# The order of first loads, K's weight split and the final stores in a hybrid GLA / sliding-window layer with a convolutional FFN

## Chip, cores and metric

One Trainium2 chip, all 8 cores. The metric is the device time of one execution in microseconds, that of the slowest core. The cores share no data while they run: each has 256 of the 2048 tokens and writes its own rows of the output.

## What is computed

The reference is one layer on `x` (1 x 2048 x 1024, float32), cut here to what matters:

```
h = rms_norm(x, norm1_w)
z = h @ w_in           # columns: g_q g_k (256 each), g_v g_r (512 each), g_low (16), s_q (512), s_k s_v (128 each)
gk = log_sigmoid(g_low @ gla_gk_w2 + gla_gk_b) / 16
o_gla = gated linear attention, 4 heads, scanned over all tokens: state = exp(sum gk) * state + k_decayed^T v
o_gla = rms_norm(o_gla, gla_norm_w) * silu(g_r)
o_swa = attention over own and previous chunk of 64, partial rotary, sinks
x = x + concat(o_gla, o_swa) @ w_out
x = x + (silu(gate) * up) @ w_down     # gate, up: halves of a causal width-3 convolution of rms_norm(x, norm2_w) @ w_up
return rms_norm(x, final_norm_w)
```

## The kernel before

**Tiling.** A core owns 256 tokens. It also holds the 128 tokens ahead of them, for the window: together 384 columns, the own tokens (`x_own`, tile `xo`, features on the partitions, 8 blocks `k` of 128 features). Since the state of the linear attention depends on all earlier tokens and the cores exchange nothing, each core runs over 14 prefix tiles of 128 earlier tokens (zero where there are none) and accumulates, for each, keys with their decay times the tile's inputs (`kx_ps`); only at the end is that product multiplied with the value weights. A prefix tile is loaded twice: `x_cols` (features on partitions, for the keys) and `x_rows` (tokens on partitions).

**Precision.** A float32 operand is split into two float32r parts, `hi` (rounded, by ScalarE) and `lo` (the rest, by VectorE), and `three` (L527, matmuls in L529 to L531) makes each product of three matmuls. So each weight tile goes through one ScalarE and one VectorE instruction before TensorE can use it (L902 and L1197 for the stream, L1100 and L1506 for K's weights, L985 and L1306 for the own tokens).

**The stream.** All large weights come as chunks of 128 x 1024 (512 KB) in one DRAM tensor, `stream`, in the order of use: 18 chunks of the projections of own tokens (`PROJ`, first `sk`, `sv`), the value weights again, 8 of `w_out`, then gate, up and down. SP issues them on its queue (L442) into a ring of 4 slots (10 later); chunk n waits until TensorE has finished with the chunk that had its slot. The first chunk waits for `xr_load0` (L428), the landing of the first prefix tile's rows. Ahead of that SP issues only the four quarters of K's weights (`wkl`, L425; columns of g_k and g_low, 272 for each of the 8 blocks).

**POOL's loads.** The other loads are issued by POOL in the order `params cols0 consts own0 pos rows0 own1 w2 window masks cols1 w_low rows1` on its own queue: `own0` and `own1` are the two halves of `x_own` (768 KB each, L479; semaphores `xo_load0` and `xo_load1`), `rows0` is the tile of `xr_load0` (512 KB, L462).

**The order of work.** Each compute engine walks a list written out by hand (`ORDER`), mixing the prefix tiles' stages with the own tokens' steps. What matters at the start:

- ScalarE: `wkl0 wkl1 cols_0 wkl2 wkl3 h0 square0 square1 w2 w_0 h1 w_1 rows_0 w_2 rstd Kb_0 sk w_3 ...`. `h0` and `h1` (L985) make the `hi` part of the two halves of the own tokens, scaled by the norm weight; `square0` and `square1` (L976) square them; each waits for its half's landing. `w2` is L1103, `w_0` the `hi` part of chunk 0 (L902).
- VectorE: `wkln0 wkl0 wkln1 wkln2 wkl1 wkln3 wkl2 wkl3 cols_0 h_lo0 rope w_0 h_lo1 w_1 ...`. `wkln` (L1500) multiplies a quarter of K's weights (2 blocks, 544 columns) by the norm weight in place; ScalarE's `wkl` then waits for `wkl_n` and rounds it (L1100), and VectorE's `wkl` subtracts (L1506).
- TensorE: `Ka_0 Kb_0` (keys of prefix tile 0; they need all of `x_cols_lo`, L1213, and K's weights quarter by quarter), then `rstd` (L593: 8 matmuls of the squares' first half, 8 of the second, on `xo_sq`), then `sk` and `sv` (24 matmuls each, blocks 0 to 3 need the first half of `h_lo`, 4 to 7 the second).

**The end.** The last down projection leaves the output in four banks: `b` = 0, 1 for tokens 0 to 127 (`fin[0]`), 2, 3 for 128 to 255 (`fin[1]`). ScalarE squares each bank with a row sum (L1167), VectorE multiplies it by the final norm weight (`y_norm`, L1638) and sums up (`add_eps`, L1642), POOL makes the reciprocal root (L523). The scaling by it: ScalarE `fin[0][:, 0:512]` (L1172) and `fin[1][:, 0:384]` (L1174), VectorE `fin[1][:, 384:]` (L1655), then `fin[0][:, 512:]` (L1657). Three stores: ScalarE's queue has the first 384 columns of `fin[1]` (L1177), SP's queue the other 640 (L444), then all of `fin[0]` (512 KB, L446).

Of the kernel before, what the change touches and what calls it, by code (L numbers as in the profile page):

```python
# [20 lines left out]
P = 128  # L21
# [90 lines left out]
def stage(item):  # L112
# [38 lines left out]
        wkln0 wkl0 wkln1 wkln2 wkl1 wkln3 wkl2 wkl3 cols_0 h_lo0 rope w_0 h_lo1 w_1 rstd tables w_2 Kb_0 newton sv  # L151
        w_3 sine gate_w cols_1 rope_sk pre_0 w_4 glo_0 low rope_sq0 cum_0 Kb_1 rows_0 cols_2 w_5 rope_sq1 rope_sq2
        pre_1 w_6 glo_1 w_7 rows_1 cum_1 rows_2 Kb_2 k0 cols_3 score1_0 pre_2 glo_2 rope_sq3 Kb_3 cum_2 rows_3
        cols_4 pre_3 glo_3 k1 cum_3 w_8 q_first w_9 Kb_4 score1_1 rows_4 score0 cols_5 pre_4 glo_4 lowb q0 w_10
        rows_5 Kb_5 q1 cum_4 cols_6 w_11 pre_5 w_12 glo_5 gk norm0 cum_5 w_13 Kb_6 w_14 cols_7 pre_6 rows_6 w_15
        glo_6 w_16 r0 norm1 cum_6 Kb_7 cols_8 rows_7 r1 pre_7 w_17 glo_7 Kb_8 rows_8 cum_7 cols_9 r3 r2 pre_8
        levels0 glo_8 mult cum_8 levels1 Kb_9 times0 cols_10 pre_9 levels2 glo_9 rows_9 cum_9 span0 times1 Kb_10
        cols_11 score2_0 pre_10 rows_10 glo_10 w_18 times2 cum_10 Kb_11 cols_12 rows_11 span1 levels3 pre_11 glo_11
        score2_1 span2 Kb_12 cum_11 span3 norm2 span4 cols_13 times3 pre_12 glo_12 span5 rows_12 span6 Kb_13 cum_12
        rows_13 pre_13 w_19 glo_13 w_20 w_21 cum_13 span7 span8 sums w_22 w_23 w_24  # L160
# [4 lines left out]
def program(nc, t_in, out):  # L165
# [255 lines left out]
    with nc.Block() as block:  # L421
        @block.sync
        def _(sp):
# [4 lines left out]
            sp.wait_ge(sem("xr_load0"), 16)  # L428
# [14 lines left out]
            sp.wait_ge(sem("fin1"), 1)  # L443
            sp.dma_start(out[P:2 * P, 384:], fin[1][:, 384:]).then_inc(sem("store"), 16)  # L444
            sp.wait_ge(sem("fin0"), 2)
            sp.dma_start(out[0:P, :], fin[0][:]).then_inc(sem("store"), 16)  # L446
            sp.wait_ge(sem("store"), 48)
# [78 lines left out]
        def _(pe):  # L526
# [15 lines left out]
            def prefix(name, i):  # L542
                u = i % 2
                bank = (a_ps, r_ps)[u]
                if name in ("Ka", "Kb"):
# [4 lines left out]
                    for k in range(KD // 2) if name == "Ka" else range(KD // 2, KD):  # L550
                        if i == 0:
                            pe.wait_ge(sem("wkl_lo"), k // 2 + 1)
                        last = three(bank[:, 0:KL], (xc[u][1][:, k], xc[u][2][:, k]), (wkl_hi[:, k], wkl_lo[:, k]),
                                     k == 0, k == KD - 1)
# [331 lines left out]
        def _(act):  # L886
# [207 lines left out]
            for item in ORDER["act"]:  # L1094
                name, i = stage(item)
                if item.startswith("wkl"):
                    q = int(item[3])
                    act.wait_ge(sem("wkl_n"), q + 1)
                    ks = slice(2 * q, 2 * q + 2)
                    act.activation(wkl_hi[:, ks], wkl_raw[:, ks], ACT.Copy).then_inc(sem("wkl_hi"), 1)  # L1100
# [73 lines left out]
            act.activation(fin[1][:, 0:384], fin[1][:, 0:384], ACT.Copy, scale=frs[:, 1:2]  # L1174
                           ).then_inc(sem("fin_first"), 1)
            act.wait_ge(sem("fin_first"), 1)
            act.dma_start(out[P:2 * P, 0:384], fin[1][:, 0:384]).then_inc(sem("store"), 16)  # L1177

        @block.vector
        def _(dve):  # L1180
# [313 lines left out]
            for item in ORDER["dve"]:  # L1494
                name, i = stage(item)
                if item.startswith("wkln"):
                    q = int(item[4])
                    ks = slice(2 * q, 2 * q + 2)
                    dve.wait_ge(sem(f"wkl_load{q}"), 16)
                    dve.tensor_tensor(wkl_raw[:, ks], wkl_raw[:, ks], norm1[:, ks].unsqueeze(2).to_broadcast([P, 2, KL]),  # L1500
                                      ALU.mult).then_inc(sem("wkl_n"), 1)
                elif item.startswith("wkl"):
                    q = int(item[3])
                    ks = slice(2 * q, 2 * q + 2)
                    dve.wait_ge(sem("wkl_hi"), q + 1)
                    dve.tensor_tensor(wkl_lo[:, ks], wkl_raw[:, ks], wkl_hi[:, ks].bitcast(F32), ALU.subtract  # L1506
# [278 lines left out]
```

## Time and profile before

| | us |
|---|---|
| three runs: lowest, median, highest | 465.1, 477.12, 500.4 |
| the profiled execution, its own time | 464.73 |
| its span on core 3, the slowest | 462.9 |
| spans of the cores | 456.4 to 462.9 |
| TensorE busy in the span of core 3 | 427.1 (92%) |
| VectorE, ScalarE busy | 350.1 (76%), 281.1 (61%) |
| DMA, mean over the span | 154 GB/s |

The span runs from a core's first to its last instruction; the execution's own time holds a little more. All rows are of core 3 where no other core is named.

### The profile page before, as it was taken

The numbers are of one execution on the slowest core, as the hardware profiler recorded it, in microseconds if no ns is written. First come the engines' busy times: TensorE is split into PE (matmuls) and PEld (weight loads), VectorE is DVE, ScalarE is ACT, GpSimd is POOL, SyncE is SP. The second block draws the span as 40 slices with busy tenths as digits, with TensorE's granted clock in tenths as the row PEclk, the third lists the DMA queues.
The fourth block names the chain that finished last, engine by engine and source line by source line (L and its number), as shares of the span: only waits on it lengthen the run. The fifth ranks groups of instructions, "written<-read, shape, count | busy, mean of one in ns | idle before, by whom it ended". The sixth has DMA issues, their size and how long they took to land.

```text
span 462.9 us, 8201 instructions; the slowest of 8 cores (456.4 to 462.9 us)
## 1 busy us (share of the span) xinstructions
PE 427.1 (92%) x3146; PEld 396.1 (86%) x3146; DVE 350.1 (76%) x635; ACT 281.1 (61%) x500; POOL 55.3 (12%) x95
## 2 busy tenths in 40 slices
PE   0669999999999999898999999999999999999993
PEld 0559999889999896796988999999999999999992
DVE  3758795778685899878666878888788788788764
ACT  2658655657875777678654666655556556556533
POOL 6010123220222223210001300000000000000000
PEclk9979999999999999979999999999999999999998
DMA  8975143353355422210563835565555555556102
GB/s 217 252 268 168 62 181 137 137 182 118 118 177 181 138 92 92 93 45 2 183 270 104 308 121 185 183 188 183 185 183 184 183 182 184 183 182 193 36 0 91
DMA packets 19846, 71.44 MB, mean 154 GB/s; under 512 B 2259, under 2 KB 2403, under 8 KB 19808
## 3 DMA queue, kind: packets, MB, share of 16 engines
q1 hardware_dynamic: 14688, 52.30, 33.9%
q0 software_dynamic: 4976, 18.42, 12.4%
q8 instruction: 25, 0.41, 0.4%
q10 hardware_dynamic: 144, 0.20, 0.1%
q14 instruction: 13, 0.11, 0.1%
HBM read 69.86 MB, written 1.05 MB: 153 GB/s over the span
## 4 chain that ended last, share of the span: by engine, by line
PE 74%; DVE 7%; DMA 7%; ACT 6%; issue 3%; POOL 2%; DVEq 0%; ACTq 0%; POOLq 0%
PE own_ps L529 8%; PE own_ps L530 8%; PE own_ps L531 8%; PE kx_ps L529 7%; PE kx_ps L531 7%; PE kx_ps L530 7%; DMA x_rows_raw<-in_x_rows 5%; PE r_ps L529 4%; PE a_ps L529 4%; PE r_ps L531 4%; PE r_ps L530 4%; PE a_ps L531 4%; PE a_ps L530 4%; DMA w_raw<-in_stream 2%; PE own_ps L676 1%
## 5 line engine op out<-in xcount | busy, mean ns | idle before, releaser
L1197 DVE TENSOR_TENSOR w_split<-w_raw,w_split 128x1024 fp32r<-128x1024 f32 x96 | 116.8, 1218 | 9.4 <-ACT w_split L902 9.3
L902 ACT ACTIVATE w_split<-w_raw 128x1024 fp32r<-128x1024 f32 x96 | 100.3, 1047 | 6.2 <-DMA w_raw<-in_stream 6.1
L529 PE MATMUL own_ps<-h_hi,w_split 128*128 128x258 f32 (+1 forms) x320 | 92.9, 290 | 4.7 <-DVE w_split L1197 4.2
L530 PE MATMUL own_ps<-h_lo,w_split 128*128 128x258 f32 (+1 forms) x320 | 92.3, 288 | 0.0
L531 PE MATMUL own_ps<-h_hi,w_split 128*128 128x258 f32 (+1 forms) x320 | 92.2, 288 | 0.0
L529 PEld LDWEIGHTS own_ps<-h_hi,w_split 128*128 128x128 f32 x320 | 61.3, 192 | 6.3 <-DVE w_split L1197 4.8
L530 PEld LDWEIGHTS own_ps<-h_lo,w_split 128*128 128x128 f32 x320 | 61.3, 191 | 0.4
L531 PEld LDWEIGHTS own_ps<-h_hi,w_split 128*128 128x128 f32 x320 | 61.1, 191 | 0.0
L529 PE MATMUL kx_ps<-kd_hi,x_rows_hi 128*128 128x256 f32 x112 | 34.1, 305 | 2.4 <-DVE kd_lo L1257 2.1
L1142 ACT ACTIVATE conv_gate<-gate_scaled,params 128x256 f32<-128x256 f32 x22 | 13.2, 602 | 37.4 <-DVE gate_scaled L1590 37.4
L529 PE MATMUL kx_ps<-w_split,gated_hi 128*128 128x512 f32 x88 | 34.7, 395 | 0.5 <-DVE gated_lo L1623 0.5
L530 PE MATMUL kx_ps<-w_split,gated_hi 128*128 128x512 f32 x88 | 34.8, 395 | 0.0
L531 PE MATMUL kx_ps<-w_split,gated_lo 128*128 128x512 f32 x88 | 34.8, 395 | 0.0
L531 PE MATMUL kx_ps<-kd_hi,x_rows_lo 128*128 128x256 f32 x112 | 32.1, 286 | 0.0
L530 PE MATMUL kx_ps<-kd_lo,x_rows_hi 128*128 128x256 f32 x112 | 32.0, 286 | 0.0
L529 PE MATMUL a_ps<-wkl_hi,x_cols_hi 128*128 128x272 f32 x56 | 17.5, 313 | 15.4 <-DVE x_cols_lo L1213 15.4
L1146 ACT ACTIVATE conv_up<-up_scaled,params 128x256 f32<-128x256 f32 x22 | 13.3, 602 | 28.8 <-DVE up_scaled L1590 28.7
L529 PEld LDWEIGHTS kx_ps<-kd_hi,x_rows_hi 128*128 128x128 f32 x112 | 21.7, 194 | 4.8 <-DVE kd_lo L1257 2.9
L529 PE MATMUL a_ps<-h_hi,w_split 128*128 128x258 f32 x88 | 25.3, 288 | 0.0
L530 PE MATMUL a_ps<-h_lo,w_split 128*128 128x258 f32 x88 | 24.9, 284 | 0.0
L531 PE MATMUL r_ps<-h_hi,w_split 128*128 128x258 f32 x88 | 24.9, 283 | 0.0
L531 PE MATMUL a_ps<-h_hi,w_split 128*128 128x258 f32 x88 | 24.9, 283 | 0.0
(390 smaller groups left out, 1143.5 us busy)
## 6 DMA issues: line engine op xcount, KB each, us to landing
w_raw<-in_stream SPq DMA_DIRECT2D x96, 512.0 KB, 4.4
x_cols_raw<-in_x_cols POOLq DMA_DIRECT2D x14, 512.0 KB, 4.7
x_rows_raw<-in_x_rows POOLq DMA_DIRECT2D x14, 512.0 KB, 4.1
x_own<-in_x_own POOLq DMA_DIRECT2D x2, 768.0 KB, 13.9
wkl_raw<-in_wkl SPq DMA_DIRECT2D x4, 272.0 KB, 5.5
masks_in<-in_masks POOLq DMA_DIRECT2D x1, 512.0 KB, 18.0
final_norm<-in_final_norm_w POOLq DMA_DIRECT2D x1, 512.0 KB, 4.7
out_dram<-fin SPq DMA_DIRECT2D x1, 512.0 KB, 3.6
```

The lines of the kernel that those rows point to most:

```text
L529: pe.matmul(dst, lhs[0], rhs[0], start=first, stop=False, skip_group_check=check)
L530: pe.matmul(dst, lhs[0], rhs[1], start=False, stop=False, skip_group_check=check)
L531: return pe.matmul(dst, lhs[1], rhs[0], start=False, stop=last, skip_group_check=check)
L676: last = pe.matmul(second(o, w), kq[r, l, c], second(kq[r, l, c], w), start=True, stop=True)
L902: act.activation(w_parts[slot(n)][0], w_raws[slot(n)][:], ACT.Copy).then_inc(sem("w_hi"), 1)
L1142: act.activation(cg[u][:], zg[u][:, 2:MIX], ACT.Identity, scale=cw[:, 2, c:c + 1], bias=cb[:, c:c + 1]).then_inc(sem("gate_tap"), 1)
L1146: act.activation(cu[u][:], zu[u][:, 2:MIX], ACT.Identity, scale=cw[:, 2, NF + c:NF + c + 1], bias=cb[:, NF + c:NF + c + 1]).then_inc(sem(" ...
L1197: dve.tensor_tensor(lo, w_raws[slot(n)][:], hi.bitcast(F32), ALU.subtract).then_inc(sem("w_lo"), 1)
```

## The change

SP's first chunk waits for the landing of `own0` instead of `rows0`; every later wait of the stream stays. The norm weight is no longer multiplied into K's weights ahead: ScalarE's rounding takes it as its scale and VectorE's subtraction multiplies by it again, both block by block (272 columns, 8 instructions each), TensorE waits block by block, and VectorE's four `wkln` steps are gone. At the end `fin[0]`'s second half is scaled ahead of `y_norm(3)`, the store of `fin[0]` is issued ahead of SP's store of `fin[1]`, and `fin[1]` is split 512 / 512 instead of 384 / 640. The lists of VectorE are otherwise in the same order (reflowed in the diff, cut here).

```diff
...
     "dve": """
-        wkln0 wkl0 wkln1 wkln2 wkl1 wkln3 wkl2 wkl3 cols_0 h_lo0 rope w_0 h_lo1 w_1 rstd tables w_2 Kb_0 newton sv
+        wkl0 wkl1 wkl2 wkl3 cols_0 h_lo0 rope w_0 h_lo1 w_1 rstd tables w_2 Kb_0 newton sv w_3 sine gate_w cols_1
...
@@ -425,7 +425,7 @@
                 sp.dma_start(wkl_raw[:, 2 * q:2 * q + 2], t_in["wkl"].rearrange("p (k n) -> p k n", k=KD)
                              [:, 2 * q:2 * q + 2]).then_inc(sem(f"wkl_load{q}"), 16)
 
-            sp.wait_ge(sem("xr_load0"), 16)
+            sp.wait_ge(sem("xo_load0"), 16)
             for n in range(len(CHUNKS)):
                 s = slot(n)
                 if nth(n):
@@ -440,10 +440,10 @@
                     sp.wait_ge(sem("gla_o"), GH)
                     sp.wait_ge(sem("mix_lo"), 1)
                 sp.dma_start(w_raws[s][:], t_in["stream"][n]).then_inc(sem(f"w_load{s}"), 16)
-            sp.wait_ge(sem("fin1"), 1)
-            sp.dma_start(out[P:2 * P, 384:], fin[1][:, 384:]).then_inc(sem("store"), 16)
             sp.wait_ge(sem("fin0"), 2)
             sp.dma_start(out[0:P, :], fin[0][:]).then_inc(sem("store"), 16)
+            sp.wait_ge(sem("fin1"), 1)
+            sp.dma_start(out[P:2 * P, 512:], fin[1][:, 512:]).then_inc(sem("store"), 16)
             sp.wait_ge(sem("store"), 48)
 
         @block.gpsimd
@@ -549,7 +549,7 @@
                         pe.wait_ge(sem("kd32"), i - 1)
                     for k in range(KD // 2) if name == "Ka" else range(KD // 2, KD):
                         if i == 0:
-                            pe.wait_ge(sem("wkl_lo"), k // 2 + 1)
+                            pe.wait_ge(sem("wkl_lo"), k + 1)
                         last = three(bank[:, 0:KL], (xc[u][1][:, k], xc[u][2][:, k]), (wkl_hi[:, k], wkl_lo[:, k]),
                                      k == 0, k == KD - 1)
                     if name == "Kb":
@@ -1095,9 +1095,11 @@
                 name, i = stage(item)
                 if item.startswith("wkl"):
                     q = int(item[3])
-                    act.wait_ge(sem("wkl_n"), q + 1)
-                    ks = slice(2 * q, 2 * q + 2)
-                    act.activation(wkl_hi[:, ks], wkl_raw[:, ks], ACT.Copy).then_inc(sem("wkl_hi"), 1)
+                    act.wait_ge(sem(f"wkl_load{q}"), 16)
+                    act.wait_ge(sem("param_load"), 16)
+                    for k in (2 * q, 2 * q + 1):
+                        act.activation(wkl_hi[:, k], wkl_raw[:, k], ACT.Copy, scale=norm1[:, k:k + 1]
+                                       ).then_inc(sem("wkl_hi"), 1)
                 elif item == "w2":
                     act.wait_ge(sem("w2_load"), 16)
                     act.activation(w2[:], w2_raw[:], ACT.Copy).then_inc(sem("w2_hi"), 1)
@@ -1171,10 +1173,10 @@
             act.wait_ge(sem("fin_rstd"), 1)
             act.activation(fin[0][:, 0:512], fin[0][:, 0:512], ACT.Copy, scale=frs[:, 0:1]).then_inc(sem("fin0"), 1)
             act.wait_ge(sem("fin_rstd"), 2)
-            act.activation(fin[1][:, 0:384], fin[1][:, 0:384], ACT.Copy, scale=frs[:, 1:2]
+            act.activation(fin[1][:, 0:512], fin[1][:, 0:512], ACT.Copy, scale=frs[:, 1:2]
                            ).then_inc(sem("fin_first"), 1)
             act.wait_ge(sem("fin_first"), 1)
-            act.dma_start(out[P:2 * P, 0:384], fin[1][:, 0:384]).then_inc(sem("store"), 16)
+            act.dma_start(out[P:2 * P, 0:512], fin[1][:, 0:512]).then_inc(sem("store"), 16)
 
         @block.vector
         def _(dve):
@@ -1493,18 +1495,13 @@
             dve.tensor_scalar(nsinks[:], sinks, -1.0, None, ALU.mult)
             for item in ORDER["dve"]:
                 name, i = stage(item)
-                if item.startswith("wkln"):
-                    q = int(item[4])
-                    ks = slice(2 * q, 2 * q + 2)
-                    dve.wait_ge(sem(f"wkl_load{q}"), 16)
-                    dve.tensor_tensor(wkl_raw[:, ks], wkl_raw[:, ks], norm1[:, ks].unsqueeze(2).to_broadcast([P, 2, KL]),
-                                      ALU.mult).then_inc(sem("wkl_n"), 1)
-                elif item.startswith("wkl"):
+                if item.startswith("wkl"):
                     q = int(item[3])
-                    ks = slice(2 * q, 2 * q + 2)
-                    dve.wait_ge(sem("wkl_hi"), q + 1)
-                    dve.tensor_tensor(wkl_lo[:, ks], wkl_raw[:, ks], wkl_hi[:, ks].bitcast(F32), ALU.subtract
-                                      ).then_inc(sem("wkl_lo"), 1)
+                    for k in (2 * q, 2 * q + 1):
+                        dve.wait_ge(sem("wkl_hi"), k + 1)
+                        dve.scalar_tensor_tensor(out=wkl_lo[:, k], in0=wkl_raw[:, k], scalar=norm1[:, k:k + 1],
+                                                 in1=wkl_hi[:, k].bitcast(F32), op0=ALU.mult, op1=ALU.subtract
+                                                 ).then_inc(sem("wkl_lo"), 1)
                 elif name:
                     prefix(name, i)
                 elif item == "tables":
@@ -1649,12 +1646,13 @@
             y_norm(1)
             y_norm(2)
             add_eps(1)
+            dve.wait_ge(sem("fin_rstd"), 1)
+            dve.wait_ge(sem("y_norm"), 2)
+            dve.tensor_scalar(fin[0][:, 512:], fin[0][:, 512:], frs[:, 0:1], None, ALU.mult).then_inc(sem("fin0"), 1)
             y_norm(3)
             dve.wait_ge(sem("fin_rstd"), 2)
             dve.wait_ge(sem("y_norm"), 4)
-            dve.tensor_scalar(fin[1][:, 384:], fin[1][:, 384:], frs[:, 1:2], None, ALU.mult).then_inc(sem("fin1"), 1)
-            dve.wait_ge(sem("fin_rstd"), 1)
-            dve.tensor_scalar(fin[0][:, 512:], fin[0][:, 512:], frs[:, 0:1], None, ALU.mult).then_inc(sem("fin0"), 1)
+            dve.tensor_scalar(fin[1][:, 512:], fin[1][:, 512:], frs[:, 1:2], None, ALU.mult).then_inc(sem("fin1"), 1)
 
 
 # ---- launch: inputs laid out for each core ----
```

## Rows read from the trace of the kernel before

**Rows 1.** Cores view: span and mean granted TensorE clock.
```profile
core 1: 456.4 us, clock 0.998
core 2: 456.4 us, clock 0.993
core 3: 462.9 us, clock 0.981
...
core 6: 459.3 us, clock 0.984
```

**Rows 2.** Chain of waits, core 3: start us, us, what.
```profile
18.64 8.77 DMA w_raw<-in_stream
27.44 1.06 ACT w_split L902
28.52 1.24 DVE w_split L1197
...
33.05 0.32 PE own_ps L529
...
38.09 0.17 PE own_ps L530
```

**Rows 3.** Timeline, core 3, up to sk: start, us, engine, line [idle before <-releaser].
```profile
14.26 2.13 ACT L985 ACTIVATE h_hi<-x_own,params 128x384 fp32r<-128x384 f32 x4 [0.89 <-DMA x_own<-in_x_own]
...
19.91 5.74 PE L593 MATMUL own_ps<-x_own_square,consts 128*128 128x384 f32 x16
...
21.27 1.49 ACT L976 ACTIVATE x_own_square<-x_own 128x1536 f32<-128x1536 f32 x1 [3.49 <-DMA x_own<-in_x_own]
...
22.66 0.40 ACT L1103 ACTIVATE w_aug<-w_raw 128x256 fp32r<-128x256 f32 x1
...
29.80 0.69 PE L529 MATMUL own_ps<-h_hi,w_split 128*128 128x384 f32 x1 [4.16 <-DVE w_split L1197]
```

**Rows 4.** Timeline, core 2, the same steps and sk's second half.
```profile
14.84 2.13 ACT L985 ACTIVATE h_hi<-x_own,params 128x384 fp32r<-128x384 f32 x4 [1.11 <-DMA x_own<-in_x_own]
...
16.59 23.71 SPq L442 DMA_DIRECT2D w_raw<-in_stream  x7
...
25.06 1.06 ACT L902 ACTIVATE w_split<-w_raw 128x1024 fp32r<-128x1024 f32 x1 [4.52 <-DMA w_raw<-in_stream]
...
27.43 0.45 PE L529 MATMUL own_ps<-h_hi,w_split 128*128 128x384 f32 x1 [1.47 <-DVE w_split L1197]
...
30.44 0.44 PE L529 MATMUL own_ps<-h_hi,w_split 128*128 128x384 f32 x1 [0.65 <-DVE h_lo L1306]
```

**Rows 5.** DMA queues (POOL's q0, SP's q1: packets, MB, share): 18.6-22, then 22-26 us.
```profile
q0 software_dynamic: 275, 1.03, 100.5%
...
q0 software_dynamic: 220, 0.80, 64.9%
q1 hardware_dynamic: 133, 0.52, 32.8%
```

**Rows 6.** Timeline, core 3: K's weights and the own tokens' lo part.
```profile
12.19 1.19 ACT L1100 ACTIVATE wkl_hi<-wkl_raw 128x544 fp32r<-128x544 f32 x2
...
12.86 1.36 DVE L1506 TENSOR_TENSOR wkl_lo<-wkl_raw,wkl_hi 128x544 fp32r<-128x544 f32 x2 [0.92 <-ACT wkl_hi L1100]
...
16.43 2.21 DVE L1306 SCALAR_TENSOR_TENSOR h_lo<-x_own,params,h_hi 128x384 fp32r<-128x384 f32 x4 [1.08 <-ACT h_hi L985]
```

**Rows 7.** Timeline, core 3, the end.
```profile
456.95 0.72 ACT L1172 ACTIVATE fin<-fin,final_rstd 128x512 f32<-128x512 f32 x1
...
457.08 0.68 DVE L1638 TENSOR_TENSOR fin<-kx_ps,final_norm 128x512 f32<-128x512 f32 x1
...
458.34 0.48 DVE L1657 TENSOR_SCALAR fin<-fin,final_rstd 128x512 f32<-128x512 f32 x1
...
458.85 0.43 SPq L446 DMA_DIRECT2D out_dram<-fin  x1
```

**Rows 8.** DMA issues at the end: size, us from issue to landing.
```profile
out_dram<-fin SPq DMA_DIRECT2D x1, 512.0 KB, 3.6
```

**Rows 9.** Windows, core 6, 180 to 220 us: busy by engine, PEclk, DMA share, GB/s.
```profile
180.00:220.00 40.00, 36.52 (x292) 31.88 (x292) 30.27 (x58) 26.71 (x56) 4.85 (x9) 0.87 0.11 41
```

More of the change, by code:

```diff
@@ L150 @@
     "dve": """
-        wkln0 wkl0 wkln1 wkln2 wkl1 wkln3 wkl2 wkl3 cols_0 h_lo0 rope w_0 h_lo1 w_1 rstd tables w_2 Kb_0 newton sv
[L152 to L160, printed above, removed]
+        wkl0 wkl1 wkl2 wkl3 cols_0 h_lo0 rope w_0 h_lo1 w_1 rstd tables w_2 Kb_0 newton sv w_3 sine gate_w cols_1
+        rope_sk pre_0 w_4 glo_0 low rope_sq0 cum_0 Kb_1 rows_0 cols_2 w_5 rope_sq1 rope_sq2 pre_1 w_6 glo_1 w_7
+        rows_1 cum_1 rows_2 Kb_2 k0 cols_3 score1_0 pre_2 glo_2 rope_sq3 Kb_3 cum_2 rows_3 cols_4 pre_3 glo_3 k1
+        cum_3 w_8 q_first w_9 Kb_4 score1_1 rows_4 score0 cols_5 pre_4 glo_4 lowb q0 w_10 rows_5 Kb_5 q1 cum_4
+        cols_6 w_11 pre_5 w_12 glo_5 gk norm0 cum_5 w_13 Kb_6 w_14 cols_7 pre_6 rows_6 w_15 glo_6 w_16 r0 norm1
+        cum_6 Kb_7 cols_8 rows_7 r1 pre_7 w_17 glo_7 Kb_8 rows_8 cum_7 cols_9 r3 r2 pre_8 levels0 glo_8 mult cum_8
+        levels1 Kb_9 times0 cols_10 pre_9 levels2 glo_9 rows_9 cum_9 span0 times1 Kb_10 cols_11 score2_0 pre_10
+        rows_10 glo_10 w_18 times2 cum_10 Kb_11 cols_12 rows_11 span1 levels3 pre_11 glo_11 score2_1 span2 Kb_12
+        cum_11 span3 norm2 span4 cols_13 times3 pre_12 glo_12 span5 rows_12 span6 Kb_13 cum_12 rows_13 pre_13 w_19
+        glo_13 w_20 w_21 cum_13 span7 span8 sums w_22 w_23 w_24
     """.split(),
```

## The prediction, made before the change was built

> **What bounds the kernel now.** I read the cores view first, because the time is that of the slowest core. The reader is to see 462.9 us on core 3 beside 456.4 on cores 1 and 2, all running one program on equal amounts of work [rows 1]. So 6.5 us of the span is something that some cores escape. Next, the chain of waits on core 3: from 18.64 us it runs through the landing of the first weight chunk (8.77 us), its two splits on ScalarE and VectorE, and then TensorE, matmul after matmul [rows 2]. From 29.80 us on TensorE is the bound; what starts it earlier can shorten the span, if nothing later takes it back. Then the timeline before that point [rows 3]: TensorE finishes the sum of squares of the own tokens (16 matmuls, from 19.91 us) and then sits idle 4.16 us until `sk`, the first projection. When it resumes, matmuls follow each other every 0.32 us; at 38 us every 0.17 us [rows 2]. That is the lower and the upper of its two clock levels (1.2 and 2.4 GHz), and the lower one follows the idle stretch.
>
> Core 2 is the control [rows 4]. There the stream is issued at 16.59 us, only 1.75 us after the first half of the own tokens lands (14.84). On core 3 the same distance is 18.64 - 14.26 = 4.38 us. On core 2 chunk 0 lands at 25.06, `sk` starts at 27.43 after a stall of only 1.47 us, and it never falls to the lower clock. 5.38 us after chunk 0's split starts (30.44) the second half of `sk` starts, released by `h_lo`: ScalarE converts `h1` only after chunk 0, and VectorE follows it. The earlier core ends 6.5 us earlier. That is my main evidence that an earlier start is not lost in the 420 us behind it.
>
> **Part 1: the stream waits for `xo_load0` instead of `xr_load0`.** It adds no DMA and moves one wait on SP's queue, which holds nothing but the stream behind it; POOL's queue of loads keeps its order.
> - Issue on core 3: 18.64 to 14.26 us, 4.4 us earlier. Landing takes 27.44 - 18.64 = 8.8 us on core 3 and 25.06 - 16.59 = 8.5 us on core 2 [rows 2, 4], so chunk 0 lands at about 23.1 us.
> - The price is paid by the second half of the own tokens, which now lands at 21.27 us [rows 3], ahead of all stream data. From 18.6 to 22 us only POOL's queue moves anything (1.03 MB, 0.30 MB/us), though the stream was issued at 18.64: its first bytes need 3.4 us or more. From 22 to 26 us the queues share: POOL's 0.80 MB (0.20 MB/us), the stream's 0.52 MB [rows 5]. With the stream issued at 14.26, sharing starts between 17.7 and 18.4 us. The last 2.9 us of the own tokens' transfer, 0.87 MB in that queue, then take 0.87 / 0.20 = 4.4 us: they land 1.5 us later, at 22.8. The near end is no delay, the far end an equal split at 0.15 MB/us from 17.7 us on, 3.6 us later (24.9). I take 1.5, as the measured sharing gives.
> - ScalarE: `square1` 22.8 + 1.49 = 24.3, `w2` 0.40 to 24.7 [rows 3]. Chunk 0 (23.1) is there by then, so its split starts at 24.7 instead of 27.44. From here I use core 2's distance: the second half of `sk` starts 5.4 us later, at 30.1, and its 12 matmuls at 0.17 us end at 32.2. TensorE's part fits before it: the second half of the squares from 24.3 takes 8 of 5.74 / 16 = 0.36 us, to 27.2, and `sk`'s first 12 matmuls 2.1 us, to 29.3.
> - Before, `sk` started at 29.80 with some 18 matmuls at 0.32 us and 6 at 0.17: end at 36.6. The first 8 squares end at 19.91 + 8 x 0.36 = 22.8, so TensorE's idle stretch shrinks to 1.5 us (22.8 to 24.3) and 0.8 us ahead of the second half of `sk`, so I expect the upper clock throughout.
> - Sum on core 3: 36.6 - 32.2 = 4.4 us earlier. On core 2, and on cores like it, only the 1.75 us.
>
> The Trainium skill, "DMA: Bandwidth & Descriptors", section "Queues, rings and completion order", says that each DMA engine goes round-robin between the rows that have work. Read as an equal split from the stream's first bytes, that is the far end above and speaks against this change; rows 5 show POOL's queue with 61% of the bytes while both were active, so the trace agrees only in part. By that rule the sum would be 463.6 to 466.3 us (rival B).
>
> **Part 2: norm weight inside the split of K's weights.** VectorE loses four multiplications of 544 columns, each about as long as the subtraction of the same size (1.36 / 2 = 0.68 us; 2.7 us in all), and does the subtraction in 8 pieces of 272 columns instead of 4 of 544; ScalarE 8 pieces instead of 4 of 0.60 [rows 6]. 272 columns lie between 256 on ScalarE (0.40 us) [rows 3] and 384 (2.13 / 4 = 0.53 there [rows 3], 2.21 / 4 = 0.55 on VectorE [rows 6]): 0.42 and 0.44 us; the ends are half and all of a present 544-column piece. The path: after `x_cols_hi` ends near 12.2 us, four ScalarE pieces to 13.9, the last VectorE piece to 14.4, `x_cols_lo` to 15.6. The first matmul now starts at 15.4. So it costs 0.2 us on core 3 (ends -0.5 and +0.9). It is hidden by the 1.5 us in which TensorE waits for the second half of the own tokens; without that cover it is 0.2. Cost taken: nothing.
>
> **Part 3: the first tile is stored first.** Now VectorE ends `fin[0]`'s half last, 458.34 + 0.48 = 458.82, and the 512 KB store goes out at 458.85 [rows 7] and lands 3.6 us later [rows 8], the last event. After: that 0.48 us piece stands ahead of `y_norm(3)` and runs 457.2 to 457.7; ScalarE's half is ready at 456.95 + 0.72 = 457.67; the large store goes out at 457.7. `y_norm(3)` moves from 457.08 to 457.7 and ends at 458.4; the last VectorE piece of `fin[1]` runs to 458.9, and its 256 KB go out at 458.9. So the last issue stays where it was, but with half the bytes, and the large store is 1.15 us ahead. The total is 1 MB and the chip's rate is shared, so the end comes between 0.3 us (half a store saved, contention as now) and 1.15 us earlier. I take 0.8.
>
> **Sum.** Core 3: 462.9 - 4.4 - 0.8 = 457.7. Core 6, 459.3 now [rows 1], gains 1.7 and 0.8 and comes to 456.8, so core 3 stays the slowest. The profiled execution took 464.73 us around a span of 462.9. 464.73 - 5.2 = 459.5 us, 1.1% less. It stands to the runs shown like this: their lowest, 465.1, is the profiled case; their median, 477.12, is 12.4 us above it.
>
> **Rivals.**
> A. The start is earlier but a later wait takes it back. For: after `sk` the own chunks share TensorE with 14 prefix tiles, each waiting for POOL's loads. Against: cores 1 and 2 against core 3. Only the store remains: 463.9.
> B, the other side: the stream starves the second half of the own tokens. Place: `square1` ahead of chunk 0's split on ScalarE and ahead of `sk` on TensorE. Price: with the landing at 24.9 or later TensorE is idle from 22.8 to 26.4, near the 4.16 us behind which it ran at the lower clock. There the second half of the squares takes 5.7 us (to 32.1) and `sk` ends at 32.1 + 4.2 = 36.3 if the upper clock is back by then, at 39 if half of it is still slow, instead of 36.6; with the store 463.6 to 466.3. It decides from a landing of about 25 us. If the tokens land at 27, `square1` ends at 28.5, the squares at 34.2 and `sk` at 38.4: 1.8 us slower at the start, 0.8 faster at the end, 465.7, slower than before. For: rows 5 measure the sharing only after 22 us; an equal split from 17.7 us on is not excluded. Against: POOL's 0.20 MB/us while both moved. The rule of the Trainium skill above is this case.
> C. The edit does little because the gap between the two loads is short: as on core 2 (1.75 us). The gap is a matter of how the loads of 8 cores fall. If in other executions the slowest core has the short gap, the gain is 1.7 + 0.8: 462.2.
> D. The clock. Between 180 and 220 us core 6 had a granted clock of 0.87 [rows 9], so 0.26 of the stretch, 10.4 us, at the lower level, at most 5.2 us of work lost; core 1 with 0.998 over its whole span [rows 1] had none. From `sk`'s end to the end of the span core 3 needs 462.9 - 36.6 = 426.3 us, core 2 456.4 - (30.4 + 2.1) = 423.9. If core 3 runs like core 2 from there, its span is 32.2 + 423.9 - 0.8 = 455.3 and the time 457.1; if the slowest core loses 2 us more than now, 461.5. Both lie round my forecast.
>
> **How the numbers follow.** My forecast with D's spread has 0.62 (456.5 to 461.5), A 0.12, B 0.10, C 0.16. All these lie within 455.5 to 466. The time measured may be a median like the one shown, and 477.12 - 5.2 = 471.9, so the range is 455.5 to 472. Two per cent is about what a measurement of this kernel can tell from no change: under 455.4 of 464.7 needs nearly twice my gain, as with D at its best and a start better still, 0.12; over 474 needs B far beyond its price, 0.04; within, 0.84.
>
> **What the profile would show.** Right: on core 3 the stream's first issue near 14.3 us; `square1` near 22.8; chunk 0's split near 24.7 and now released by ScalarE's own order, not by a DMA; TensorE's stall ahead of `sk` under 1 us, a stall on `h_lo` of some 0.7 us instead; granted clock 1.0 between 30 and 35 us; the 512 KB store issued some 1.1 us ahead of the last. Wrong: `square1` after 25 us, matmuls at 0.32 us in `sk`, the spans of cores 1 and 3 still 6 us apart, or the prefix tiles' waits grown by what the start gained.

## The result, and the profile after

The changed kernel took 462.01 us (median of 7 runs) beside 465.63 us of the kernel before on the same chip; the ratio is 0.993, 95% interval 0.9909 to 0.9951. So the change is a gain of 0.7% (0.5 to 0.9%), some 3.3 us, where I had forecast 5.2 us (1.1%). Some executions of either kernel are several per cent longer on a whole die; the ratios leave them out, and 477.12 us, the median shown ahead of the prediction, was of that kind. The profiled execution of the changed kernel took 461.84 us.

The cores view after, against [rows 1]:

```profile
core 0: 456.5 us, clock 0.998
core 1: 454.1 us, clock 0.993
core 2: 454.8 us, clock 0.992
core 3: 456.8 us, clock 0.993
core 4: 453.3 us, clock 0.993
core 5: 455.7 us, clock 0.993
core 6: 458.3 us, clock 0.985
core 7: 460.0 us, clock 0.985
```

The mean of the 8 spans falls from 459.5 to 456.2 us. Core 3 falls by 6.1 us, and core 7 is now the slowest: 460.0, from 460.6.

The start of core 3, timeline after (start us, us, engine, line, operation, idle before and its releaser), against [rows 3]:

```profile
16.08 2.88 SPq L442 DMA_DIRECT2D w_raw<-in_stream  x4
16.09 2.13 ACT L985 ACTIVATE h_hi<-x_own,params 128x384 fp32r<-128x384 f32 x4 [1.19 <-DMA x_own<-in_x_own]
...
16.62 0.60 PE L529 MATMUL a_ps<-wkl_hi,x_cols_hi 128*128 128x272 f32 x1 [16.62 <-DVE x_cols_lo L1215]
...
23.77 1.48 ACT L976 ACTIVATE x_own_square<-x_own 128x1536 f32<-128x1536 f32 x1 [4.18 <-DMA x_own<-in_x_own]
...
25.31 2.85 PE L593 MATMUL own_ps<-x_own_square,consts 128*128 128x384 f32 x8 [1.24 <-ACT x_own_square L976]
25.47 1.04 ACT L902 ACTIVATE w_split<-w_raw 128x1024 fp32r<-128x1024 f32 x1
...
27.82 0.51 PE L529 MATMUL own_ps<-h_hi,w_split 128*128 128x384 f32 x1
...
30.83 0.45 PE L529 MATMUL own_ps<-h_hi,w_split 128*128 128x384 f32 x1 [0.58 <-DVE h_lo L1308]
```

The stream goes out in the moment in which the first half of the own tokens lands (16.08), their second half comes at 23.77, and chunk 0's split at 25.47 has no DMA in brackets: the chunk lay ready. TensorE's stall ahead of `sk` is gone (27.82 without a wait), the one on `h_lo` is 0.58 us, and the matmuls follow every 0.17 us throughout. All of this core's times are some 1.8 us late against [rows 3], as its first own tokens landed at 16.09 instead of 14.26 in this execution. So distances are to be compared, or all cores (us; means over the 8 cores of each profiled execution, where nothing else is said):

| | before | after |
|---|---|---|
| stream issued | 18.2 | 15.1 |
| first to second half of the own tokens | 5.2 | 6.2 |
| chunk 0's split starts, mean (latest core) | 26.9 (28.8) | 24.4 (25.5) |
| last matmul of `sk` starts, mean | 34.7 | 31.9 |
| the same, first and last core | 32.5 and 36.7 | 30.7 and 32.9 |
| clock of the late cores (0, 3, 5, 7), 20 to 40 us | 0.83 to 0.91 | 1.00 |

The DMA queues of core 3 after (queue, packets, MB, share), from the stream's issue on, 16 to 19.5 us:

```profile
q0 software_dynamic: 218, 0.91, 94.2%
```

and 19.5 to 23.8 us:

```profile
q0 software_dynamic: 233, 0.92, 63.5%
q1 hardware_dynamic: 145, 0.55, 35.9%
```

Behind its issue the stream moves nothing for 3.4 us and more (its first bytes come at 19.8 us, 3.7 us behind; at 22.0 in [rows 5]), and then POOL's queue has 63% of the bytes: the same sharing as [rows 5], some 2.2 us earlier. The Trainium skill ("DMA: Bandwidth & Descriptors", section "Queues, rings and completion order") has each DMA engine go round-robin between the rows that have work; the trace agrees in that both queues move from then on. The equal split of the bytes, which I had read into it, is not what the trace shows.

K's weights on core 3, against [rows 6]:

```profile
12.19 1.06 ACT L912 ACTIVATE x_cols_hi<-x_cols_raw 128x1024 fp32r<-128x1024 f32 x1 [3.54 <-DMA x_cols_raw<-in_x_cols]
13.15 1.74 ACT L1101 ACTIVATE wkl_hi<-wkl_raw,params 128x272 fp32r<-128x272 f32 x4
13.69 1.74 DVE L1502 SCALAR_TENSOR_TENSOR wkl_lo<-wkl_raw,params,wkl_hi 128x272 fp32r<-128x272 f32 x4 [4.51 <-ACT wkl_hi L1101]
```

A piece of 272 columns takes 0.435 us on either engine (1.74 / 4). From the start of `x_cols_hi` to TensorE's first matmul it is 4.43 us on all eight cores (16.62 - 12.19 here); before, it was 4.19 on five cores and 5.2 to 5.4 on three.

The end of core 7, against [rows 7]:

```profile
454.80 0.72 ACT L1174 ACTIVATE fin<-fin,final_rstd 128x512 f32<-128x512 f32 x1
...
455.54 0.35 SPq L444 DMA_DIRECT2D out_dram<-fin  x1
...
456.61 0.40 ACTq L1179 DMA_DIRECT2D out_dram<-fin  x1
456.64 0.34 SPq L446 DMA_DIRECT2D out_dram<-fin  x1
```

and its DMA issues (size, us to landing), against [rows 8]:

```profile
out_dram<-fin SPq DMA_DIRECT2D x1, 512.0 KB, 2.7
...
out_dram<-fin SPq DMA_DIRECT2D x1, 256.0 KB, 3.0
```

The large store goes out 1.10 us ahead of the last. In both versions ScalarE scales the first half of `fin[0]` right behind its last squares: at 454.80 here, at 456.95 in [rows 7]. The span's end lies 460.0 - 454.8 = 5.2 us behind that, instead of 462.9 - 456.95 = 5.95. Over the cores it is 5.2 to 5.4 us, instead of 5.9 to 6.0.

**Where the rest went.** The starts of some matmuls of TensorE, counted in order of time on each core, show where a core falls behind:

| matmul no. | 120 | 400 | 700 | 1200 | 1400 | last |
|---|---|---|---|---|---|---|
| before, core 2 | 40.5 | 75.9 | 115.3 | 177.0 | 201.7 | 449.2 |
| before, core 3 | 44.6 | 80.0 | 120.0 | 181.7 | 208.1 | 455.6 |
| after, core 3 | 40.9 | 76.4 | 116.5 | 178.1 | 202.8 | 450.3 |
| after, core 7 | 39.7 | 75.2 | 116.4 | 178.2 | 206.0 | 453.5 |

Core 7 is 0.8 us ahead of the old core 2 after the start and 4.3 us behind it at the end. It loses 1.8 us between matmuls 400 and 700, and 3.0 us between 1200 and 1400. The second loss is the clock. Windows of core 7 (busy by engine, PEclk, DMA share, GB/s), against [rows 9]:

```profile
180.00:220.00 40.00, 36.53 (x292) 31.81 (x291) 30.31 (x59) 26.89 (x57) 5.00 (x9) 0.87 0.12 41
```

and 3 us each:

```profile
188.00:191.00 3.00, 1.22 (x18) 1.08 (x16) 2.90 (x8) 2.97 (x11) 1.31 (x3) 0.90 0.00 0
191.00:194.00 3.00, 3.00 (x21) 2.88 (x20) 1.77 (x7) 3.00 (x15) 0.00 (x0) 0.50 0.03 5
...
200.00:203.00 3.00, 3.00 (x27) 2.77 (x25) 0.73 (x4) 1.69 (x4) 0.62 (x1) 0.90 0.42 132
```

The timeline there:

```profile
187.34 1.75 DVE L1476 TENSOR_REDUCE minus_max<-prob 128x8 f32<-128x1536 f32 x1
187.36 1.11 PE L676 MATMUL own_ps<-k_q_levels 64*128 64x64 f32 x16
...
189.41 0.78 DVE L1431 COPY_PREDICATED intra<-level_masks,own_ps 128x256 f32<-128x256 uint8 x2
...
190.25 1.89 PE L676 MATMUL own_ps<-k_q_levels 64*128 64x64 f32 x16 [1.78 <-DVE intra L1431]
```

TensorE waits 1.78 us for `intra`. VectorE copies it only after a maximum over the scores (TENSOR_REDUCE, 1.75 us). Then the granted clock is at its lower level (0.50, 1.2 GHz) from 190.4 to 200.6 us, and the same 16 small matmuls take 1.89 us instead of 1.11. The stretch at the lower level is as long on core 6, 3.4 us on cores 1 to 5, and core 0 has none. Core 2 of before, the one compared with here, has 3.4 us of it as well. Core 3 of before has 6.8 us and lost 1.6 us in the same place; core 7 of before has 3.4 us (0.96 from 180 to 220 us) and lost nothing.

### The profile page after: what moved, and what is told of

Read it like the earlier page. It is cut to its first block, busy times and chain, and to the rows that moved or that the text cites. A ratio compares the mean times of both kernels' runs of the same rounds, so it can differ in the third digit from the quotient of the medians.

```text
span 460.0 us, 8210 instructions; the slowest of 8 cores (453.3 to 460.0 us)
## 1 busy us (share of the span) xinstructions
PE 426.4 (93%) x3146; PEld 395.2 (86%) x3146; DVE 348.2 (76%) x635; ACT 282.3 (61%) x504; POOL 53.7 (12%) x95
## 4 chain that ended last, share of the span: by engine, by line
PE 64%; DVE 6%; ACT 5%; issue 2%; POOL 1%; DVEq 0%; ACTq 0%
PE kx_ps L529 7%; PE kx_ps L531 6%; PE kx_ps L530 6%; PE own_ps L529 6%; PE own_ps L530 6%; PE own_ps L531 6%; PE r_ps L529 4%; PE a_ps L529 4%; PE r_ps L531 3%; PE r_ps L530 3%; PE a_ps L531 3%; PE a_ps L530 3%; PE own_ps L676 1%; DVE w_split L1199 1%; ACT w_split L902 1%
## 5 line engine op out<-in xcount | busy, mean ns | idle before, releaser
L529 PE MATMUL own_ps<-h_hi,w_split 128*128 128x258 f32 (+1 forms) x320 | 91.8, 287 | 1.7 <-DVE h_lo L1308 0.6
L531 PE MATMUL own_ps<-h_hi,w_split 128*128 128x258 f32 (+1 forms) x320 | 91.2, 285 | 0.0
L530 PE MATMUL own_ps<-h_lo,w_split 128*128 128x258 f32 (+1 forms) x320 | 91.2, 285 | 0.0
L529 PEld LDWEIGHTS own_ps<-h_hi,w_split 128*128 128x128 f32 x320 | 60.4, 189 | 3.6 <-DVE w_split L1199 1.2
L531 PEld LDWEIGHTS own_ps<-h_hi,w_split 128*128 128x128 f32 x320 | 60.2, 188 | 0.0
L529 PE MATMUL kx_ps<-w_split,gated_hi 128*128 128x512 f32 x88 | 34.7, 395 | 0.5 <-DVE gated_lo L1620 0.5
L1148 ACT ACTIVATE conv_up<-up_scaled,params 128x256 f32<-128x256 f32 x22 | 13.3, 602 | 28.8 <-DVE up_scaled L1587 28.7
L529 PEld LDWEIGHTS a_ps<-wkl_hi,x_cols_hi 128*128 128x128 f32 x56 | 11.3, 202 | 16.4 <-DVE x_cols_lo L1215 16.0
L529 PE MATMUL a_ps<-h_hi,w_split 128*128 128x258 f32 x88 | 25.3, 288 | 0.0
```

The costliest lines, as they stand in the source:

```text
L529: pe.matmul(dst, lhs[0], rhs[0], start=first, stop=False, skip_group_check=check)
L530: pe.matmul(dst, lhs[0], rhs[1], start=False, stop=False, skip_group_check=check)
L531: return pe.matmul(dst, lhs[1], rhs[0], start=False, stop=last, skip_group_check=check)
L1148: act.activation(cu[u][:], zu[u][:, 2:MIX], ACT.Identity, scale=cw[:, 2, NF + c:NF + c + 1], bias=cb[:, NF + c:NF + c + 1]).then_inc(sem(" ...
```

## The experiments

Each ratio is to the kernel before, run on the same chip, with its 95% interval.

**The parts alone.** e1 is the kernel before with part 1 only:

```diff
-            sp.wait_ge(sem("xr_load0"), 16)
+            sp.wait_ge(sem("xo_load0"), 16)
```

> The kernel before with the first chunk waiting for xo_load0 and nothing else changed. If the earlier stream is what the change is worth: sk starts 2 to 4 us earlier on the cores whose rows0 came 4 us after own0, ratio about 0.995 (463.4 of 465.6 us), and the 512 KB store still lands last, 3.6 us after its issue. If the start gain is taken back later (rival A): ratio 1.000 and the rest of the span, from chunk 0's split on, 3 us longer than before on the same clock.

462.68 us, ratio 0.9949 (0.9924 to 0.9975). Chunk 0's split starts at 23.4 to 25.9 us on all cores, and no core has less than clock 1.00 between 20 and 40 us.

e2 is the changed kernel with that line as before, so parts 2 and 3:

> The changed kernel with the first chunk waiting for xr_load0 again (parts 2 and 3 alone). If the stream carries the gain and the stores some 0.8 us: ratio 0.998 (464.8). If the split of K's weights matters as well: below 0.996. Rival, the stores alone carry the measured 0.993: ratio 0.993.

465.06 us, 0.999 (0.9972 to 1.0009). Two cores split chunk 0 at 28.6 and 29.0 us again, at clocks of 0.83 and 0.91 from 20 to 40 us.

e8 is part 2 alone: the changed kernel with the first wait and the whole end as before.

> The kernel before with the norm weight inside the split of K's weights alone (part 2). By my sum: ScalarE pieces of 0.42 to 0.44 us, first matmul of Ka_0 within -0.8 to +0.3 us of before, hidden; ratio 1.000 plus or minus 0.002. If the split matters: ratio 0.997 or less.

466.42 us, 1.0016 (0.9991 to 1.0042); the distance from `x_cols_hi` to the first matmul is 4.43 us on seven cores, 5.5 on one. So part 1 is the gain; part 2 has none that this can measure, and part 3 is too small to be seen by itself in the time of the slowest core. The mean of the 8 spans varies less from one execution to the next: over all those of e2 it is 0.6 us (plus or minus 0.5) under the kernel before's, which agrees with the 0.6 to 0.75 us read from the trace for part 3, and in e8 0.2 us (plus or minus 0.5).

**The starved own tokens (rival B).** e6 issues the stream with no wait at all:

```diff
-            sp.wait_ge(sem("xo_load0"), 16)
             for n in range(len(CHUNKS)):
```

> The changed kernel with no wait ahead of the first chunk: the stream goes out right behind K's weights, near 2.6 us. Rival B's mechanism with more room: the stream takes its share while the own tokens are on the way, the second half lands at 26 us or later, the chunks are there long before it, square1 and not a DMA of the stream sets sk, TensorE idles over 3 us ahead of the second half of the squares and runs it at 0.7 us a matmul; sk ends after 36 us; ratio 1.00 or more. If the queues don't disturb one another so much: own tokens by 23 us, ratio as the changed kernel, 0.993, or below.

468.0 us, 1.0027 (0.9999 to 1.0055). The spans are 458.2 to 467.4. Core 7, timeline:

```profile
18.38 2.14 ACT L984 ACTIVATE h_hi<-x_own,params 128x384 fp32r<-128x384 f32 x4 [3.65 <-DMA x_own<-in_x_own]
...
22.04 2.82 PE L592 MATMUL own_ps<-x_own_square,consts 128*128 128x384 f32 x8 [0.62 <-ACT x_own_square L975]
...
29.59 1.49 ACT L975 ACTIVATE x_own_square<-x_own 128x1536 f32<-128x1536 f32 x1 [7.70 <-DMA x_own<-in_x_own]
...
31.13 5.49 PE L592 MATMUL own_ps<-x_own_square,consts 128*128 128x384 f32 x8 [6.27 <-ACT x_own_square L975]
31.29 1.04 ACT L901 ACTIVATE w_split<-w_raw 128x1024 fp32r<-128x1024 f32 x1
```

The first half of the own tokens lands at 18.6 us on the mean of the cores instead of 15.1, and the second comes 8.9 us after it instead of 6.2 (11.2 on this core). TensorE stands idle and goes through the second half of the squares in 5.49 us instead of the 2.82 of the first (granted clock from 20 to 40 us: 0.74). The mechanism that I had called B is real. The kernel that waits for `xo_load0` stays clear of it, and the one without a wait does not.

**Own tokens together.** e5 is e3 (below) with POOL's loads in another order:

```diff
-        params cols0 consts own0 pos rows0 own1 w2 window masks cols1 w_low rows1
+        params cols0 consts own0 own1 pos rows0 w2 window masks cols1 w_low rows1
```

> e3 with both halves of the own tokens loaded ahead of the positions and rows0 (POOL's order own0 own1 pos rows0). If on the late cores the second half of the own tokens now sets chunk 0's split (25.0 to 25.5 us in the changed kernel): it lands by 20 us on all cores, chunk 0's landing sets the split, near 24 us on all, and the slowest core gains up to 1 us on e3, ratio 0.987 to 0.990. If the split's time is set by chunk 0's landing anyway: as e3, 0.989, with splits up to 25.5 us.

461.95 us, 0.9906 (0.9871 to 0.994), beside 0.9894 of e3: no gain. Core 7, timeline:

```profile
14.52 4.11 SPq L443 DMA_DIRECT2D w_raw<-in_stream  x4
...
16.57 2.84 ACT L981 ACTIVATE x_own_square<-x_own 128x1536 f32<-128x1536 f32 x2
...
26.12 1.06 ACT L907 ACTIVATE w_split<-w_raw 128x1024 fp32r<-128x1024 f32 x1 [2.36 <-DMA w_raw<-in_stream]
```

The second square follows the first without a wait, so both halves of the tokens are there by 18 us, and chunk 0, issued at 14.52, splits only at 26.12, 11.6 us later, waiting for its landing. On core 4 it is 27.0, on the mean of the cores 25.5, and in e3 24.1. So the tokens are early and the chunk pays for it. Why, is open: on this core the stream's first bytes come 5.6 us behind its issue (3.8 in the changed kernel), but POOL's queue moves no more bytes in that time (1.0 MB, and 1.2 MB there).

**The clock in the middle.** e3 is the changed kernel with 14 matmuls of zero weights ahead of `span3`, the item whose matmuls wait for `intra`; they add zeros to an accumulator and leave the result as it is:

```diff
+                if item in ('span3',):
+                    pe.wait_ge(sem("nil"), 1)
+                    for _ in range(14):
+                        pe.matmul(kx_ps[:, 0, 0:QK], nil[:], w2[:], start=False, stop=False, skip_group_check=True)
```

> The changed kernel with 14 matmuls of zero weights (adding zero to kx_ps, 256 columns each, some 1.7 us in all) in TensorE's 1.78 us wait ahead of span3. If that wait is what lets the clock fall between 180 and 220 us, and the fall costs the slowest core 4 us: granted clock 0.96 or more in that stretch on all cores, slowest span about 456, time 458, ratio 0.984. If the fall has another cause (the small matmuls of the spans themselves): clocks of 0.87 to 0.96 as before and ratio 0.993.

460.18 us, 0.9894 (0.9872 to 0.9916). Core 6, where the changed kernel had 0.87, timeline and window:

```profile
187.94 1.11 PE L681 MATMUL own_ps<-k_q_levels 64*128 64x64 f32 x16
188.98 1.91 PE L591 MATMUL kx_ps<-w_aug,nil 128*128 128x256 f32 x14
190.84 1.11 PE L681 MATMUL own_ps<-k_q_levels 64*128 64x64 f32 x16
```

```profile
180.00:220.00 40.00, 37.78 (x329) 32.51 (x330) 32.06 (x61) 27.43 (x59) 5.22 (x9) 1.00 0.12 41
```

The 14 matmuls fill the wait (188.98 to 190.84), and the small ones behind it take 1.11 us. All eight cores have 1.00 from 180 to 220 us; the spans are 453.2 to 457.8. In none of the six executions of e3 is the mean clock of a core under 0.992; in those of the changed kernel that the ratio counts, the lowest is 0.985. It is the fastest full version that ran: 0.9894, where the changed kernel has 0.993 (and 0.9941 in e11).

e4 puts the same into the kernel before:

> The kernel before with the same 14 matmuls. If the fall of the clock is a separate loss that both kernels have: 2 to 4 us less than the kernel before, ratio 0.992 to 0.996, and the late start of sk still there (29 to 31 us, at 0.32 us a matmul). If it has another cause: ratio 1.000.

463.53 us, 0.9965 (0.9948 to 0.9983): 1.6 us, with all clocks at 1.00 there, and three late starts left (27.9 to 28.9 us, clock 0.91). e9 has 7 matmuls instead of 14:

> e3 with 7 added matmuls instead of 14: TensorE works some 0.9 us of the 1.78 us wait ahead of span3 and idles the rest. If the clock falls by how idle TensorE is around that wait: the fall is back on some cores (0.96 or less between 180 and 220 us), ratio between e3's 0.989 and the changed kernel's 0.993. If any work in the wait is enough: no fall, ratio 0.989.

460.89 us, 0.9904 (0.9882 to 0.9926), and clock 1.00 from 180 to 220 us on all cores: here half was enough, with 0.76 us of the wait left. Its slowest core (460.8) lost 5.5 us between matmuls 400 and 700. e10 has the 14 ahead of `span0` instead:

> The 14 added matmuls ahead of span0 (near 164 us), where the changed kernel's TensorE doesn't wait, and none ahead of span3. If what e3 gains comes from filling the wait: clocks between 180 and 220 us as in the changed kernel (0.87 to 1.00) and 1.7 us of added work, ratio 0.993 to 0.997. If the added work or the shifted addresses help by themselves: 0.989.

465.01 us, 0.9976 (0.995 to 1.0002), clocks of 0.87 to 1.00 from 180 to 220 us. So the added matmuls help in this wait, and not by being there: neither the added work nor the shifted addresses do it elsewhere. That they would not help at another place inside the stretch from 180 to 220 us is not tested.

e7 takes VectorE's maximum out of `score2_1` and puts it three steps later, just ahead of `span3`, so that the products that TensorE waits for (`span2` on VectorE) are copied first; `norm2` moves behind `span4`:

```diff
-        ... score2_1 span2 Kb_12 cum_11 span3 norm2 span4 cols_13
+        ... score2_1 span2 Kb_12 cum_11 max2 span3 span4 norm2 cols_13
```

(`score2_1` no longer holds the maximum, `max2` does; on ScalarE `lowT_12` goes ahead of `exp2`.)

> The changed kernel without added matmuls; VectorE copies span2's products ahead of the 1.75 us maximum of score2_1 instead of behind it (and ScalarE's lowT_12 goes ahead of exp2). If TensorE's 1.78 us wait ahead of span3 is the place where the clock is lost: the wait falls to 1 us or less, the fall to 1.2 GHz becomes rarer, slowest core 1 to 4 us less than in the changed kernel, ratio 0.985 to 0.990. If the later maximum only moves the wait to pre_12 or turn21: ratio 0.993 or more.

465.52 us, 0.9983 (0.996 to 1.0006). TensorE's waits from 175 to 225 us on core 7 (what for, us in total, times, longest):

```profile
PE own_ps L696 <- DVE prob L1476: 2.6, 1, 2.6
PE own_ps L658 <- DVE intra L1423: 2.0, 2, 1.1
```

in place of, in the changed kernel:

```profile
PE own_ps L676 <- DVE intra L1431: 1.8, 1, 1.8
```

The wait is cut up, not removed: the attention's chain (maximum, exponent, norm) is late now and costs 2.6 us at one place. The clock was still 0.87 to 0.96. From `sk`'s last matmul to the end the mean core needs 428.2 us, and 424.3 in the changed kernel; 1.2 of these 3.9 us fall between matmuls 400 and 700 (see the loads, below), the others behind. This reordering gains nothing of what the filler gets.

**The loads in between.** e11 is the changed kernel run once more:

> The changed kernel once more, on the chip and beside the runs of the two above, so that they can be compared: ratio 0.993 plus or minus 0.002; the slowest core is again one with a low clock between 180 and 220 us or a late start.

463.25 us, 0.9941 (0.9919 to 0.9963), spans to 462.8. On its core 3, chunk 0's split starts at 25.1 us, and it still ends 6 us behind core 3 of the first profile. TensorE's waits there from 69 to 84 us, and the load issued at 69.67:

```profile
PE r_ps L559 <- DVE low_aug L1223: 1.2, 1, 1.2
PE kx_ps L529 <- DVE kd_lo L1259: 0.9, 1, 0.9
```

```profile
x_rows_raw<-in_x_rows POOLq DMA_DIRECT2D x1, 512.0 KB, 5.8
```

The 4th rows tile takes 5.8 us to land, and the keys' matmuls of that tile wait for what hangs on it. Between matmuls 400 and 700 this core needs 43.3 us (76.0 to 119.3), core 2 of before 39.3: a loss of 4.0 us. Of the two waits the one of 0.9 us stands on core 2 of before as well, so the late load adds 1.2 us of waiting. Right behind it the clock is at its lower level for 3.4 us (0.89 from 69 to 84 us), which is up to 1.7 us of work; the last 1.1 us are not accounted for. From 180 to 220 us this core had 0.87, and 0.96 in the first profile, which is the other part of its 6 us. Over the 14 profiled executions of this study (8 cores each) the loss against core 2 of before goes with that landing:

| landing of the 4th rows tile, us | cores | mean loss, matmul 400 to 700, us | from, to |
|---|---|---|---|
| under 4.0 | 16 | -0.6 | -1.1, 0.1 |
| 4.0 to 4.4 | 34 | 0.1 | -0.7, 1.7 |
| 4.5 to 4.9 | 34 | 0.6 | -0.2, 2.6 |
| 5.0 to 5.4 | 18 | 1.9 | 0.4, 6.4 |
| 5.5 and more | 10 | 3.1 | 1.6, 5.5 |

The largest losses have the clock in them as well. On nine of the 112 cores it fell to its lower level between these two matmuls, for 3.4 to 10.2 us, and these nine are the ones that lost most, 2.9 to 6.4 us; without such a stretch no core lost more than 2.8 us. So a late load, like the wait ahead of `span3`, is paid twice: as a wait and as the slow matmuls behind it.

And the landing goes with how close together the cores issue it: in the kernel before the issues spread over 69.6 to 73.9 us (standard deviation 1.6) and land in 4.3 us on the mean; after, 67.8 to 70.0 (0.8) and 4.4; e11 0.5 and 5.1; e9 0.4 and 5.2. Over the 14 executions the correlation of spread and mean landing is -0.68. The Trainium skill ("HBM Reference", section "Specifications (TRN2)") says that the two cores of a pair share their memory's bandwidth; no run here shows which cores slow which.

e13 tests this by taking traffic away: of prefix tile 4's columns, issued 0.6 us behind that rows tile, one eighth is loaded, and POOL writes zeros in place of the rest (ScalarE waits for them too, not shown here). So it leaves out seven eighths of what the keys of that tile are made from.

```diff
+                ks = slice(0, 1 if i == 4 else KD)
-                pool.dma_start(xc[i % 2][0][:], t_in["x_cols"][i].rearrange("p (k n) -> p k n", k=KD)
+                pool.dma_start(xc[i % 2][0][:, ks], t_in["x_cols"][i].rearrange("p (k n) -> p k n", k=KD)[:, ks]
                                ).then_inc(sem(f"xc_load{i % 2}"), 16)
+                if i == 4:
+                    pool.memset(xc[0][0][:, 1:], 0.0).then_inc(sem("xc_zero"), 1)
```

> The changed kernel with less traffic beside one load: of the columns of prefix tile 4, which POOL issues 0.6 us behind the 4th rows tile (67.8 to 70.0 us), only the first of 8 blocks is loaded (64 KB instead of 512), and POOL writes zeros into the rest; ScalarE waits for both. Left out: the keys of tile 4 are computed from an eighth of its features. Theory 1 (the loads of the cores slow one another, since they now fall close together): this halves the bytes in flight there, so the 4th rows tile lands within 4.0 us on all cores (4.4 on the mean in the changed kernel, up to 6.7 in kernels with closer starts), and no core falls more than 1 us behind between its 300th and its 700th matmul; the time falls by the 1 to 2 us that the slowest cores lose there, ratio 0.988 to 0.992. Theory 2 (each load is slow by itself, or beside the stream's chunks; the columns have nothing to do with it): landings stay at 4.4 to 5.1 us on the mean, cores fall 1.5 to 4 us behind as before, ratio 0.993 to 0.996 as for the changed kernel.

0.9876 (0.9856 to 0.9896) from three executions of it; lowest 459.95 us. The landing is 4.4 us on the mean and 4.7 at most, with issues as close as 0.6. That is below e11 (5.1, 6.4) and e9 (5.2, 6.7), but equal to the first profile of the changed kernel (4.4, 5.0), and not the 4.0 that theory 1 had asked for. Four cores still lose 1.0 to 2.4 us between matmuls 400 and 700. Nor can the better time be put down to it: the clock from 180 to 220 us was 0.96 or 1.00 on all cores of this execution. Neither theory has its numbers. Half the bytes at most trim the worst landings. That the cores slow one another is suggested by the correlation, and not shown.

## Why the prediction came out as it did

- **What bounds: the late start of some cores.** Right in the main: e1 alone gives 0.5%, and without it (e2) the ratio can't be told from 1. But the comparison of cores on which I rested it was weaker than I made it. Core 1 splits chunk 0 only 1.0 us ahead of core 3 (26.5 and 27.4 us) and ends 6.5 us earlier; core 0 splits it 1.4 us behind core 3 (28.8) and ends 1.4 us earlier.
- **Core 3's start, 4.4 us.** The mechanism was right at each station: issue with the landing of the first half, sharing of the queues 3.7 us later (forecast 3.4 or more) at 63% for POOL, the second half late by 0.7 us on this core and by 1.0 on the mean (forecast 1.5), chunk 0 released by ScalarE's order, no stall ahead of `sk`, 0.6 us on `h_lo` (forecast 0.7), upper clock throughout. `sk` ends at 33.0 instead of 36.7, 3.7 us earlier. In distances it was better than forecast: from the first half's landing to the end of `sk` 16.9 us, where I had 17.9 (32.2 - 14.26). But that landing itself is 1.8 us later in this execution. The mean core gained 2.8 us there.
- **Part 2, nothing.** Right, for the reason given: 0.24 us on the path (forecast 0.2), and TensorE waits for the own tokens anyway. The rounding pieces were 0.435 us (0.42 and 0.44).
- **Part 3, 0.8 us.** Right: 0.6 to 0.75 over the cores, read from the traces.
- **"So core 3 stays the slowest."** This step failed. I subtracted the gain of the slowest core from its span and checked core 6 against it, as if each core kept its 430 us behind the start. They don't: core 7 needed 432.6 us from chunk 0's split to its end before and 435.7 after, core 3 435.5 and 431.3. In the trace before, the eight cores already needed from 429.9 to 435.5 us for it, and I had compared only cores 2 and 3 behind the start. Two losses fall on other cores in each execution. The clock (rival D) I had seen and given a spread, 456.5 to 461.5; the 462.0 measured lie just above it. The loss behind a late rows tile, 1.8 us in the first profile of the changed kernel and 4.0 in e11, I had not seen. The sum of 5.2 us should have been the gain of the mean core: 2.8 us at the end of `sk` and 0.7 at the end. The mean of the spans fell by 3.3 us, and the measured ratio says the same. Other runs agree: over all executions that the ratios count, e1 takes 2.6 us off the mean span and 2.5 off the slowest, e11 2.8 and 3.0.
- **Rival A** did not occur on the mean: from the start of `sk`'s last matmul to the end the mean core needs 424.8 us before and 424.3 after, and 0.7 of that is the store. What is taken back is taken from single cores, by a wait of rival A's kind (the late rows tile) and by the clock.
- **Rival C, 462.2**, had the number, and half of the reason: the gap between the two loads was short on four cores of the profile before (1.7 to 1.8 us) and long on four (4.0 to 4.4), so the stream goes out 3.1 us earlier on the mean, not 4.4. But the slowest core did have the long gap; that its gain did not come through is the work of the two losses.
- **Rival B** did not occur with this wait, and did when the wait went (e6).

## What to carry to other kernels

Where the time is that of the slowest of eight cores, and a different one each time, expect a cure for what delayed the slowest to be worth the gain of the mean core and not of that core, as it was here: the next loss is waiting on another. Look at how far each core's distances vary between two points, not only at the one that came last. The prefetch did best right behind the load that the engines need first, and neither ahead of it (e6) nor behind what is needed later. And a wait of 1.78 us on TensorE in the midst of small matmuls was worth filling with matmuls of zeros (e3, e4, e9): look at the granted clock behind such waits.

## What was not expected of the hardware

- A wait of 1.78 us on TensorE, between groups of 64 x 64 matmuls, stands on all 16 cores of the two kernels' profiles. On 14 of them, seven in each, the clock fell within 2.3 us of its end and stayed at 1.2 GHz (granted clock 0.50) for 3.4 to 10.2 us; on two it did not fall. And 7 or 14 full-width matmuls of zeros in its place prevented that on all cores of the profiles of e3, e4 and e9. The stall of 4.16 us ahead of `sk` was the longer one, but filling this one gave 0.4% (e3 against the changed kernel) and 0.35% (e4 against the one before), where the whole of part 1 gave 0.5%.
- The first bytes of the stream's queue, which starts beside POOL's full one, came 3.1 to 4.3 us behind the issue (all cores, both kernels), and chunk 0, 512 KB, took 8.2 to 9.9 us to land, in e5 up to 11.6. What sets the difference is open.
- The same 512 KB load took 3.6 to 6.7 us to land from one core to another in the middle of the kernel, with the 512 KB of columns 0.6 us behind it, and on the mean the longer, the closer together the eight cores issued it (the correlation above).
